# Root norms of a 256-token model: sums on all partitions, root and reciprocal on 256 columns

## What was changed

The ones become the stationary side and the squares the moving side, 256 columns wide, so that each matmul leaves the sums on all 128 partitions in one bank. ScalarE takes the root of `sum / D + eps` from that bank into the SBUF tile `rstd` (the epsilon is a column of a new small tile), VectorE takes the reciprocal in place over 256 columns, and `apply_root` reads that tile. The scaling on VectorE and the spreading on TensorE are gone from these norms; `pair_norm_stage` keeps the old way.

```diff
@@ -35,6 +35,7 @@
 D_FF = 2816
 GLU = 256
 LN_EPS, NORM_EPS, GN_EPS = 1e-5, 1e-6, 64e-5
+LN_EPS_AT, NORM_EPS_AT = 0, 1
 ALPHA = 2.0 ** 0.25
 RW_HEADS = D // HEAD
 MB_INNER, MB_GROUPS, MB_STATE, MB_HEADS = 2 * D, 8, 128, 32
@@ -389,6 +390,7 @@
         self.by_token = sb("by_token", [P, 8])
         self.zeros = nc.alloc_sbuf_tensor("zeros_split", [P, 4 * P], mybir.dt.float32r)
         self.rstd = sb("rstd", [P, SEQ])
+        self.eps = sb("eps", [P, 2])
         self.small = sb("small", [P, 704])
         self.state = sb("state", [P, 2, 512])
         self.narrow = self.state[:, 0, :].rearrange("p (b t) -> p b t", b=2)
@@ -633,8 +635,8 @@
     bank = lambda h: core.psum[:, 4 + h % 4, :]
     with core.nc.Block() as block:
         x_loaded, consts_loaded, cols_loaded = (core.event(n) for n in ("x_loaded", "consts_loaded", "cols_loaded"))
-        summed, centered, squared, square_sums, root_spread = (core.event(n) for n in (
-            "x_summed", "centered", "squared", "square_sum", "spread"))
+        summed, centered, squared, square_sums, eps_set = (core.event(n) for n in (
+            "x_summed", "centered", "squared", "square_sum", "eps_set"))
         c_loaded, silu_ready, step = core.event("c_loaded"), core.event("c_silu"), core.event("ada_step")
         loaded = [core.event(f"ada_loaded{q}") for q in range(4)]
         table_ready, buckets_loaded, distances, copied, stored = (
@@ -665,7 +667,8 @@
             act.wait_ge(consts_loaded.sem, consts_loaded.at(16))
             act.activation(core.zeros[:].rearrange("p (a t) -> p a t", t=P), core.const("zeros").unsqueeze(1).to_broadcast([P, 4, P]), ACT.Copy)
             center_on_scalar(core, act, cent, squares, centered, squared)
-            root_of_tokens(core, act)
+            act.wait_ge(eps_set.sem, eps_set.at(1))
+            root_of_sums(core, act, 0, square_sums, LN_EPS_AT)
             for h in range(HEADS_A):
                 act.wait_ge(distances.sem, distances.at(h + 1))
                 act.activation(rows[h // 4][:, (h % 4) * 512:(h % 4 + 1) * 512], bank(h), ACT.Copy)\
@@ -673,11 +676,13 @@
 
         @block.gpsimd
         def _(pool):
+            pool.memset(core.eps[:, LN_EPS_AT:LN_EPS_AT + 1], LN_EPS)
+            pool.memset(core.eps[:, NORM_EPS_AT:NORM_EPS_AT + 1], NORM_EPS).then_inc(eps_set.sem, eps_set.count(1))
             pair_sums(core, pool, squares, squared, core.event("x_paired"), per=2)
 
         @block.tensor
         def _(pe):
-            inverse, paired = core.event("inverse"), core.event("x_paired")
+            paired = core.event("x_paired")
 
             def distance_rows(first, last):
                 for h in range(first, last):
@@ -692,9 +697,7 @@
             pe.wait_ge(table_ready.sem, table_ready.at(17))
             pe.wait_ge(buckets_loaded.sem, buckets_loaded.at(16))
             distance_rows(0, 2)
-            token_sums(core, pe, squares[:, 0:KC:2, :], 0, paired, square_sums, n=KC // 2)
-            pe.wait_ge(inverse.sem, inverse.at(1))
-            spread_tokens(core, pe, 2, ROOT_BANK, root_spread)
+            sums_everywhere(core, pe, squares[:, 0:KC:2, :], 0, paired, square_sums, n=KC // 2)
             distance_rows(2, HEADS_A)
 
         @block.vector
@@ -709,8 +712,7 @@
             center_on_vector(core, dve, cent, core.x, centered, MEAN_BANK)
             dve.wait_ge(silu_ready.sem, silu_ready.at(1))
             quarters(0)
-            dve.wait_ge(square_sums.sem, square_sums.at(1))
-            inverse_root_of_tokens(core, dve, 0, float(D), LN_EPS)
+            inverse_of_root(core, dve)
             for k in range(1, FIRST_HALVES):
                 quarters(k)
             dve.wait_ge(step.sem, step.at(4 * FIRST_HALVES))
@@ -749,23 +751,21 @@
 
 def paired_sums(core, pe, squares, bank, paired, squared, summed):
 
-    ones = core.const("ones")[:, 0:1]
     for c in (0, 4, 2, 5, 6, 7):
         if c < KC // 2:
             pe.wait_ge(paired.sem, paired.at(c // 2 + 1))
         else:
             pe.wait_ge(squared.sem, squared.at(c + 1))
-        for t in range(2):
-            last = pe.matmul(core.psum[:, bank + t, 0:1], squares[:, c, t * P:(t + 1) * P], ones, start=(c == 0), stop=(c == KC - 1))
+        last = pe.matmul(core.psum[:, bank, 0:SEQ], core.const("ones"), squares[:, c, :], start=(c == 0), stop=(c == KC - 1))
     last.then_inc(summed.sem, summed.count(1))
 
 
-def sums_everywhere(core, pe, rows, bank, arrived, summed):
-
-    for c in range(KC):
+def sums_everywhere(core, pe, rows, bank, arrived, summed, n=KC):
+
+    for c in range(n):
         if arrived:
             pe.wait_ge(arrived.sem, arrived.at(c + 1))
-        last = pe.matmul(core.psum[:, bank, 0:SEQ], core.const("ones"), rows[:, c, :], start=(c == 0), stop=(c == KC - 1))
+        last = pe.matmul(core.psum[:, bank, 0:SEQ], core.const("ones"), rows[:, c, :], start=(c == 0), stop=(c == n - 1))
     last.then_inc(summed.sem, summed.count(1))
 
 
@@ -814,14 +814,29 @@
     dve.reciprocal(core.by_token[:, 2:2 + n], core.by_token[:, 2:2 + n]).then_inc(inverse.sem, inverse.count(1))
 
 
+def root_of_sums(core, act, bank, summed, eps_column, turn=0):
+
+    rooted = core.event("rooted")
+    act.wait_ge(summed.sem, summed.at(1))
+    act.activation(core.rstd[:], core.psum[:, bank, 0:SEQ], ACT.Sqrt, scale=1.0 / D, bias=core.eps[:, eps_column:eps_column + 1])\
+        .then_inc(rooted.sem, rooted.count(1))
+
+
+def inverse_of_root(core, dve, turn=0):
+
+    rooted, inverse = core.event("rooted"), core.event("inverse")
+    dve.wait_ge(rooted.sem, rooted.at(turn + 1))
+    dve.reciprocal(core.rstd[:], core.rstd[:]).then_inc(inverse.sem, inverse.count(1))
+
+
 class NextNorm:
 
 
 
 
-    def __init__(self, core, kind, squares, bank, eps=NORM_EPS, turn=0):
-        self.core, self.kind, self.squares, self.bank, self.eps, self.turn = core, kind, squares, bank, eps, turn
-        self.ready, self.squared, self.summed, self.spread = (core.event(n) for n in ("x_ready", "x_squared", "x_summed", "x_spread"))
+    def __init__(self, core, kind, squares, bank, turn=0):
+        self.core, self.kind, self.squares, self.bank, self.turn = core, kind, squares, bank, turn
+        self.ready, self.squared, self.summed = (core.event(n) for n in ("x_ready", "x_squared", "x_summed"))
         self.paired = core.event("x_paired")
 
     def on_gpsimd(self, pool):
@@ -833,10 +848,7 @@
         if self.kind == "mean":
             sums_everywhere(core, pe, core.x, self.bank, self.ready, self.summed)
         else:
-            inverse = core.event("inverse")
             paired_sums(core, pe, self.squares, self.bank, self.paired, self.squared, self.summed)
-            pe.wait_ge(inverse.sem, inverse.at(self.turn + 1))
-            spread_tokens(core, pe, 2, ROOT_BANK, self.spread)
 
     def square(self, act, c):
         act.wait_ge(self.ready.sem, self.ready.at(c + 1))
@@ -846,18 +858,17 @@
         if self.kind == "root":
             for c in range(KC):
                 self.square(act, c)
-            root_of_tokens(self.core, act, self.turn)
+            root_of_sums(self.core, act, self.bank, self.summed, NORM_EPS_AT, self.turn)
 
     def on_vector(self, dve):
         if self.kind == "root":
-            dve.wait_ge(self.summed.sem, self.summed.at(1))
-            inverse_root_of_tokens(self.core, dve, self.bank, float(D), self.eps, self.turn)
+            inverse_of_root(self.core, dve, self.turn)
 
 
 def apply_root(core, dve, out, rows, gain, c):
 
     applied = core.event("norm_applied")
-    dve.scalar_tensor_tensor(out[:, c, :], rows[:, c, :], gain[:, c:c + 1], core.psum[:, ROOT_BANK, 0:SEQ], ALU.mult, ALU.mult)\
+    dve.scalar_tensor_tensor(out[:, c, :], rows[:, c, :], gain[:, c:c + 1], core.rstd[:], ALU.mult, ALU.mult)\
         .then_inc(applied.sem, applied.count(1))
 
 
@@ -888,31 +899,28 @@
 
 
     with core.nc.Block() as block:
-        centered, squared, summed, spread, shifted = (
-            core.event(n) for n in ("centered", "squared", "square_sum", "spread", "x_ready"))
+        centered, squared, summed, shifted, inverse = (
+            core.event(n) for n in ("centered", "squared", "square_sum", "x_ready", "inverse"))
         after = NextNorm(core, then, squares, next_bank, turn=1) if then else None
         center_paired = core.event("center_paired")
 
         @block.tensor
         def _(pe):
-            inverse = core.event("inverse")
-            token_sums(core, pe, squares[:, 0:KC:2, :], 4, center_paired, summed, n=KC // 2)
-            pe.wait_ge(inverse.sem, inverse.at(1))
-            spread_tokens(core, pe, 2, ROOT_BANK, spread)
+            sums_everywhere(core, pe, squares[:, 0:KC:2, :], 4, center_paired, summed, n=KC // 2)
             if after:
                 after.on_tensor(pe)
 
         @block.scalar
         def _(act):
             center_on_scalar(core, act, cent, squares, centered, squared)
-            root_of_tokens(core, act)
+            root_of_sums(core, act, 4, summed, LN_EPS_AT)
```

(7 more changed lines are left out.)

## The computation

```python
def _normalize(x):
    xf = x.astype(jnp.float32)
    mu = jnp.mean(xf, axis=-1, keepdims=True)
    var = jnp.mean(jnp.square(xf - mu), axis=-1, keepdims=True)
    return (xf - mu) * lax.rsqrt(var + LN_EPS)

def rms_norm(x, g, eps=NORM_EPS):
    xf = x.astype(jnp.float32)
    y = xf * lax.rsqrt(jnp.mean(xf * xf, axis=-1, keepdims=True) + eps)
    return (y * g.astype(jnp.float32)).astype(x.dtype)

def adaln(x, g, shift, scale):
    return rms_norm(x, g) * (1 + scale[:, None, :]) + shift[:, None, :]
...
        h = adaln(x, norm_g[i, 0], shift[:, 0], scale[:, 0])
        x = x + MACARON_W * gate[:, 0, None] * swiglu(h, ffn_w_in[i, 0], ffn_w_out[i, 0])
```

## The kernel as it stood

| what | value |
|---|---|
| median of 3 timed runs | 3372.08 us (3369.48 to 3373.5) |
| profiled execution, its span (first to last instruction) | 3367.9 us |
| mean granted TensorE clock, share of full speed | 0.931 |
| TensorE busy, matmul and weight load | 3090.6 us (92%) and 2753.4 us (82%) |
| VectorE busy | 2435.7 us (72%) |
| ScalarE busy | 1680.4 us (50%) |
| GpSimd busy | 134.1 us (4%) |

### Profiler output for the unedited kernel

The page is one execution under the profiler, slowest core; times in us unless marked ns, Lnnn a source line. Parts: engine busy times, 40 slices in busy tenths (PEclk is TensorE's granted clock), DMA queues, the critical chain, the costliest instruction groups (busy, mean ns, idle before and its releaser), DMA issues. The chain is left out here.

```text
span 3367.9 us, 58567 instructions
## 1 busy us (share of the span) xinstructions
PE 3090.6 (92%) x23849; PEld 2753.4 (82%) x23849; DVE 2435.7 (72%) x3648; ACT 1680.4 (50%) x2444; POOL 134.1 (4%) x152
## 2 busy tenths in 40 slices
PE   7679999899888899999987999999899998988899
PEld 6577777689887789898976899899689898978798
DVE  6669999778765468787577587785668788674555
ACT  4437777654552354544553445544554545442444
POOL 0010000100102000000000000000000000011000
PEclk8779999999999799999986999999899999998899
DMA  9347999767410267586430386774057687300442
GB/s 383 141 175 295 370 369 366 292 244 307 188 69 4 78 253 307 225 312 262 162 128 1 119 312 262 265 307 193 11 225 306 231 310 272 123 2 3 160 183 83
DMA packets 77517, 698.67 MB, mean 207 GB/s; under 512 B 8432, under 2 KB 12528, under 8 KB 55408
## 3 DMA queue, kind: packets, MB, share of 16 engines
q1 hardware_dynamic: 30928, 525.65, 39.7%
q10 hardware_dynamic: 42912, 157.31, 12.3%
q0 software_dynamic: 3456, 12.58, 1.0%
HBM read 691.31 MB, written 4.19 MB: 207 GB/s over the span
## 5 line engine op out<-in xcount | busy, mean ns | idle before, releaser
L1074 PE MATMUL banks<-u_split,w_split 128*128 128x512 f32 x2816 | 1014.9, 403 | 22.9 <-DVE u_split L1319 21.0
L1143 ACT ACTIVATE w_split<-ring 128x1024 fp32r<-128x1024 f32 x513 | 541.3, 1058 | 672.1 <-PE banks L1075 406.5
L1250 DVE TENSOR_TENSOR w_split<-ring,w_split 128x1024 fp32r<-128x1024 f32 x513 | 625.5, 1222 | 293.3 <-ACT w_split L1143 288.7
L1075 PE MATMUL banks<-u_split,w_split 128*128 128x256 f32 x2816 | 797.3, 283 | 0.0
L1074 PEld LDWEIGHTS banks<-u_split,w_split 128*128 128x128 f32 x2816 | 537.3, 191 | 158.8 <-issue 17.9
L1075 PEld LDWEIGHTS banks<-u_split,w_split 128*128 128x128 f32 x2816 | 539.7, 192 | 0.0
L1066 PE MATMUL banks<-h_split,w_split 128*128 128x256 f32 x1408 | 400.6, 285 | 7.9 <-DVE w_split L1250 7.9
L1067 PE MATMUL banks<-h_split,w_split 128*128 128x256 f32 x1408 | 400.5, 284 | 0.0
L1068 PE MATMUL banks<-h_split,w_split 128*128 128x256 f32 x1408 | 400.4, 284 | 0.0
L520 PE MATMUL banks<-bufs_split,ring_split 128*128 128x256 f32 x1376 | 397.0, 289 | 0.0
L584 DVE CUSTOM_DVE_ANT_0 bufs<-bufs 128x1024 f32<-128x1024 f32 x300 | 357.0, 1224 | 12.7 <-DVE w_split L1250 12.7
(11 more groups left out here) (489 smaller groups left out, 4931.5 us busy)
## 6 DMA issues: line engine op xcount, KB each, us to landing
ring<-stream SPq DMA_DIRECT2D x155, 3072.0 KB, 10.9
bufs<-ada ACTq DMA_DIRECT2D x296, 512.0 KB, 10.4
bufs<-ada POOLq DMA_DIRECT2D x23, 512.0 KB, 6.7
bufs<-ada SPq DMA_DIRECT2D x3, 2048.0 KB, 16.1
ring<-stream SPq DMA_DIRECT2D x2, 2688.0 KB, 10.0
bufs<-c_rows SPq DMA_DIRECT2D x9, 512.0 KB, 4.3
ring<-stream SPq DMA_DIRECT2D x1, 2704.0 KB, 13.1
ring<-stream SPq DMA_DIRECT2D x1, 2176.0 KB, 8.9
```

The source lines that it names most:

```text
L1074: pe.matmul(bank.rearrange("p (a t) -> p a t", a=2), w_high, u_split[:, k, :, :], start=(k == 0), stop=False, skip_group_check=True)
L1075: return pe.matmul(bank[:, 0:SEQ], w_low, u_split[:, k, 0, :], start=False, stop=(k == KC - 1), skip_group_check=True)
L1143: nc.scalar.activation(w_split[:, slot, 0, :], piece(j, b), ACT.Copy).then_inc(high.sem, 1)
L1250: e = nc.vector.tensor_tensor(w_split[:, slot, 1, :], piece(j, b), w_split[:, slot, 0, :].bitcast(F32), ALU.subtract)
```

## Measured

About level: a run takes 0.18% more time than it did.

The changed kernel took 3377.18 us (median of 14 runs, 3373.50 to 3381.03), the kernel before 3369.80 us over 14 runs beside them. The ratio is 1.0018, with a 95% interval of 1.0010 to 1.0026: slower by 3.4 to 8.8 us, 6.1 us at the middle. The profiled execution spans 3373.7 us against 3367.9.

What follows compares the result with a forecast made beforehand. Everything at each of the 16 changed norms was taken to wait on one serial chain, lengthened by the wide reciprocal. Closing norms 3.5, centring norms 0.9 and first stage 1.3 sum to 5.7 us, giving 3377.8 us, range 3373 to 3382.5.

Steps and rivals of the forecast that it cites:

- closing norms: Eleven norms that close a stage: chain 2.57 us for 2.20, about 0.35 us slower each, about +3.5 us in all.
- centring norms: Three norms whose next step waits on the same serial chain: about +0.3 us each, 0.9 us in the sum.
- first stage: VectorE, running quarters without a break, gains the wide reciprocal, loses two small operations and a gap: about +1.3 us.
- gain products: Multiplications by the gain after each changed norm's inverse root: reading SBUF in place of PSUM was expected to make no difference.
- The forecast's own stronger case: Wide sums end no sooner: 0.45 us at each of fifteen later norms, 1.4 us in the first stage, 3380 us.
- its call: Whole kernel: 3377.8 us, within the 0.2% line at 3378.8; chances 0.51 within, 0.42 slower, 0.07 faster.
- Sums: Sums of squares after the last projection: twelve 256-column matmuls need about 2.8 us, no more than the 24 one-column ones.
- Price of the reciprocal: VectorE's reciprocal at each changed norm: from 165 to about 1741 ns, taking the duration to go by columns.
- the norm behind the last: The extra norm behind one centring norm: slower sums before it in the old kernel, so it about breaks even.
- The rival: Spread-beside experiment: TensorE's missing work behind the sums matters through the granted clock, over 3 us from the changed kernel; no chance given.

## Looking back

### Why the prediction was right

**The main cause.** The change lengthens the serial chain of every norm, and that chain sets the end. The reciprocal over 256 columns takes 1.753 us where the one over two columns took 0.165; the scaling and the spread over partitions that went away were worth less. With the reciprocal cut to two columns and nothing else shortened (the values are then no longer normalized), the kernel took 3346.98 us, 30.8 us less than the changed kernel on the same chip, and the time from the sums to the first gain product fell from 2.62 to 1.03 us at the closing norms. The changed kernel took 3377.18 us against 3369.80, a ratio of 1.0018 (1.0010 to 1.0026).

**The forecast.** It said 3377.8 us, 5.7 us above the time before, from about 0.35 us at each of eleven closing norms (3.5 in all), 0.3 at each of three centring norms and 1.3 in the first stage, with the gain products at no cost. The mechanism came out, and so did the loss: 6.1 us, with 3.4 to 8.8 as the interval. But the terms were too small, 9.4 us for the chains and 2.3 us for what the gain products cost GpSimd and VectorE, and what balanced them wasn't foreseen: that the sum still came out is in part luck. So is the time itself, 0.6 us off: it was counted from 3372.08 us, the median of three runs, where the 14 runs gave 3369.80. The forecast's own stronger case, 0.45 us at each of the fifteen later norms, 1.4 us in the first stage and 3380 us, was nearer to the chains: they lost 0.51 us on average and 1.7. The runs don't part its call, within 0.2% (chance 0.51), from slower (0.42): the ratio is 1.0018, and a second set of 12 runs of the changed kernel gave 1.0023 (1.0015 to 1.0032).

- *Sums.* "Twelve wide matmuls need no more than 24 narrow ones" held: 2.83 us against 2.81 at the closing norms.
- *Price of the reciprocal.* It was read from a 256-column one on 32 partitions (1.741 us). On 128 partitions it took 1.753: the duration goes by columns.
- *Closing norms, the term mis-sized.* 0.35 us was read at one norm, whose spread ran at a granted clock of about half and took 1.22 us. That holds for six of the eleven, which lost 0.37 to 0.39 us each. At the other five TensorE had its full clock when the spread began and spread in 0.71 to 1.04 us; they lost 0.57 to 0.90 us. The term was 6.1 us, not 3.5.
- *Centring norms and the norm behind the last.* The three lost 0.38 to 0.39 us each for the 0.3 forecast. The norm behind the last was to break even, and nearly did: its chain grew by 0.4 us, and the wide sums before it took 5.0 us for 5.7.
- *First stage, also too small.* 1.9 us from the end of the sums to the next stage's first gain product, in both traces of the changed kernel, for the 1.3 forecast; 1.7 from the start, since the sums ended 0.2 us sooner in the first. The ScalarE table load (1.28 us) fell behind the sums, and VectorE waited 0.41 us for the root. It is the only norm where ScalarE also waits for the epsilon; whether that wait moved the load wasn't tried.
- *Gain products, the step that was wrong.* "No difference" holds for 125 of the 128 products, 0.475 us before and 0.48 after; three beside GpSimd took 0.83 to 0.95. And where GpSimd works beside them, in the two RWKV mixers, GpSimd's operation went from 0.60 to 0.83 us and VectorE's next one from 0.60 to 0.83, and the first matmul of the projections came 1.0 to 1.1 us later in each. With the inverse root kept in PSUM both went back to 0.61 and 0.60 us. The Trainium skill, page "SBUF — State Buffer", section "Who interferes with whom", says that a VectorE instruction with two SBUF inputs contends with a GpSimd instruction that reads SBUF, and that one with at most one SBUF input, outside the 2-port modes, does not. By that rule, the trace agrees: product and differences overlap in both cases, and only the second input's place changed.
- *What balanced it.* Chains (9.4 us) and this contention (2.3 us, with 0.2 us at a third place) make 11.7 us, and the first trace is only 5.8 us longer. The remaining -5.9 us lie in the stretches between the norms, and the larger ones go with TensorE's granted clock. The two RWKV mixers were 4.2 and 4.3 us shorter than before in one trace of the changed kernel, at a granted clock of 0.91 in both for 0.88 and 0.89 before, and 1.7 and 1.3 us in another, at 0.89 and 0.90, whose span was 3.8 us longer. Two stretches went the other way in both traces: the mixer of the first block took 2.7 to 2.9 us longer, at a granted clock of 0.82 for 0.84, and the mixture of experts 3.9, where the last twelve matmuls took 5.5 us at half clock for 3.1 us at full clock before, after the same 2.77 us of idle time. The Trainium skill, page "TensorE: Matmul & The Clock Gate", section "What's actually happening", says that the clock is set by how busy the engine has been recently. No run here tests that; the traces show that the work just ahead doesn't settle the level at a given place, since the same twelve matmuls after the same wait ran at either one. Over the whole kernel the mean granted clock was 0.934 to 0.938 in all 26 runs of the changed kernel and 0.928 to 0.933 in 29 of the kernel before. With the spread run again beside the reciprocal it was 0.935 to 0.939, so its absence isn't what raised the clock; what did, and what it is worth in time, no run shows.

**The rival.** That TensorE's missing work, not the chain, cost the time was put to the test by two spreading matmuls run beside the reciprocal: 3378.57 us, 0.8 us from the changed kernel on the same chip, and the loss stayed. Which single stretch will get which clock could not be settled: three executions with the changed kernel's TensorE work lost 3.8 to 3.9 us in the mixture of experts, while one with the same TensorE work and the two-column reciprocal, and the one with the spread beside, did not (-0.1 and +0.5 us). Why is open.

### What to carry to other kernels

A row of values for 256 tokens costs VectorE's reciprocal by its columns, not by its partitions: on 128 partitions by 2 columns it took 0.165 us, by 256 columns 1.753, and on 32 partitions by 256 columns 1.741. Keeping the two-column form was worth the two hops and the spread (0.71 to 1.22 us) that it needs, since both stand on the same serial chain; count such a chain at more than one place, because one of its terms may run at two clocks. When an operand moves from PSUM to SBUF, look for GpSimd work beside its reader before calling the move free.

### What was not expected of the hardware

- With both tensors in SBUF 125 of 128 gain products kept their 0.47 to 0.49 us, and what ran beside and behind them paid: GpSimd's difference 0.83 for 0.60 us, VectorE's next operation as much.
- Twelve matmuls of one expert took 3.1 us in one kernel and 5.5 us in the next, with the same idle time of 2.77 us ahead of them, at granted clocks of 1.0 and 0.5.
- Two executions of one kernel differed by 2.5 and 3.0 us in its two RWKV mixers while every norm's chain agreed within 0.02 us.
